# Key and value caches laid out by the host in the order in which the attention reads them

## The edit

The host hands over the caches in another layout. The 896 wanted positions come first, in the order of the kernel's seven tiles. Keys are transposed, so that a row of DRAM is one head dimension and its 896 wanted positions lie together (3584 bytes); values lie so that a partition's seven rows of 256 are together (7168 bytes). Each pair of units has one key load and one value load for ten, 32 loads in all for 160. The transposes (`pe_smp_t`) and the copies (`dve_smp_k`) are gone, and with them their semaphores; the scores read the loaded tile. Masks, tile order and buffer places of the cache tiles stay as they were.

```diff
-    cache_k = din("cache_k_d", [4, 2048, 1024])
-    cache_v = din("cache_v_d", [4, 2048, 1024])
+    cache_k = din("cache_k_d", [4, KC, 128, 2048])
+    cache_v = din("cache_v_d", [4, 4, 128, 16, 256])
...
-    c_kt = [at("c_kt%d" % i, 58624 + i * 1792, [128, 896], BF16) for i in range(2)]
-    c_k = [at("c_k%d" % i, 111232 + i * 7168, [128, 7, 256], BF16) for i in range(2)]
+    c_kt = [at("c_kt%d" % i, 111232 + i * 7168, [128, 2, 896], BF16) for i in range(2)]
...
-            for cache, dst in ((cache_k, c_k[j % 2]), (cache_v, c_v[j % 2])):
-                o = int(cache[s].offset) + q * 256
-                for t in range(4):
-                    src = bass.AP(cache.tensor, o + t * 1024, [[16 * 1024, 32], [512 * 1024, 3], [1, 256]])
-                    e.dma_start(out=dst[t * 32:(t + 1) * 32, 0:3, :], in_=src).then_inc(d_ck[j % 2], 16)
-                src = bass.AP(cache.tensor, o + 1536 * 1024, [[1024, 128], [128 * 1024, 4], [1, 256]])
-                e.dma_start(out=dst[:, 3:7, :], in_=src).then_inc(d_ck[j % 2], 16)
+            src = bass.AP(cache_k.tensor, int(cache_k[s, 2 * q].offset), [[2048, 128], [128 * 2048, 2], [1, 896]])
+            e.dma_start(out=c_kt[j % 2], in_=src).then_inc(d_ck[j % 2], 16)
+            e.dma_start(out=c_v[j % 2], in_=cache_v[s, q, :, 0:7, :]).then_inc(d_ck[j % 2], 16)
...
-                if m % 6 == 0 and m < NSET:
-                    pe_smp_t(e, m // 6)
-                elif m % 6 == 4 and m < NSET:
+                if m % 6 == 4 and m < NSET:
                     pe_smp_s(e, m // 6)
...
-            if n % 6 == 3 and n < NSET:
-                dve_smp_k(e, n // 6)
...
-    def pe_smp_t(e, u):
...
-        for tile in range(7):
-            m = e.transpose(psB[:, tile * 128:(tile + 1) * 128], c_k[j % 2][:, tile, u % 2 * 128:u % 2 * 128 + 128], ident_b)
-        m.then_inc(p_ckt, 1)
-
-    def dve_smp_k(e, u):
...
-        e.tensor_copy(out=c_kt[u % 2], in_=psB[:, 0:896]).then_inc(v_ckt, 1)
...
     def pe_smp_s(e, u):
...
-        e.wait_ge(v_ckt, u + 1)
+        j = u // 2
+        if u % 2 == 0:
+            e.wait_ge(d_ck[j % 2], 32 * (j // 2 + 1))
...
-            e.matmul(psF[:, 6, tile * 24:tile * 24 + 24], lhsT=c_kt[u % 2][:, tile * 128:(tile + 1) * 128], rhs=q, start=True, stop=True)
+            e.matmul(psF[:, 6, tile * 24:tile * 24 + 24], lhsT=c_kt[j % 2][:, u % 2, tile * 128:(tile + 1) * 128], rhs=q, start=True, stop=True)
```

More of the change, by code:

```diff
@@ L429, in build_program @@
     v_nm = sem("v_nm")
-    p_ckt = sem("p_ckt")
-    v_ckt = sem("v_ckt")
     p_cs = sem("p_cs")
@@ L2868, in dve_att_n @@
         e.tensor_tensor(out=oT[w * 512][num, c, :], in0=psF[num, 4 + st % 2, :], in1=t_nf[num], op=ALU.mult).then_inc(v_nm, 1)
-    def pe_smp_t(e, u):
[L2873 to L2877, removed]
-        for tile in range(7):
-            m = e.transpose(psB[:, tile * 128:(tile + 1) * 128], c_k[j % 2][:, tile, u % 2 * 128:u % 2 * 128 + 128], ident_b)
-        m.then_inc(p_ckt, 1)
-    def dve_smp_k(e, u):
-        e.wait_ge(p_ckt, u + 1)
-        if u >= 2:
-            e.wait_ge(p_cs, u - 1)
-        e.tensor_copy(out=c_kt[u % 2], in_=psB[:, 0:896]).then_inc(v_ckt, 1)
     def pe_smp_s(e, u):
@@ L3176, in _prep_inputs @@
     shared["ropet"] = np.ascontiguousarray(np.concatenate([rt[:, :, perm], rt[:, :, T:]], 2))
+    used = np.concatenate([16 * (32 * t_ + pidx % 32) + pidx // 32 for t_ in range(3)] + [np.arange(1536, 2048)])
+    rows = np.concatenate([used, np.setdiff1d(np.arange(2048), used)])
     per_core = []
@@ L3191, in _prep_inputs @@
         m["state_in"] = np.ascontiguousarray(sg.transpose(0, 2, 1, 3))
-        m["cache_k_d"] = np.asarray(inp["cache_k"], f)[4 * c:4 * c + 4].reshape(4, 2048, 1024)
-        m["cache_v_d"] = np.asarray(inp["cache_v"], f)[4 * c:4 * c + 4].reshape(4, 2048, 1024)
+        ck = np.asarray(inp["cache_k"], f)[4 * c:4 * c + 4].reshape(4, 2048, 1024)
+        m["cache_k_d"] = np.ascontiguousarray(ck[:, rows].transpose(0, 2, 1).reshape(4, KC, 128, 2048))
+        cv = np.asarray(inp["cache_v"], f)[4 * c:4 * c + 4].reshape(4, 2048, 1024)
+        m["cache_v_d"] = np.ascontiguousarray(cv[:, rows].reshape(4, 16, 128, 4, 256).transpose(0, 3, 2, 1, 4))
         per_core.append(m)
```

## What the kernel has to compute

```python
DIL_WINDOWS = (128, 512, 2048)
DIL_DILATIONS = (1, 4, 16)

def dilated_group_sample(q, k_ctx, v_ctx, dil, steps, wb):
    T = q.shape[1]
    idx = wb + np.arange(T)[:, None] - dil * np.arange(steps + 1)[None, :]
    valid = idx >= 0
    idx = np.maximum(idx, 0)
    kg = k_ctx[:, idx]
    vg = v_ctx[:, idx]
    s = jnp.einsum('bthe,btjhe->bhtj', q, kg) * DIL_SCALE
    p, lse = masked_softmax(s, jnp.asarray(valid)[None, None])
    o = jnp.einsum('bhtj,btjhe->bthe', p, vg.astype(jnp.float32))
    return o, lse.transpose(0, 2, 1)
```

## Where the time went without the edit

| what | us or share |
|---|---|
| device time, median of 2 | 3244.62 us |
| the profiled execution's own time | 3252.96 us |
| its span on the slowest core (core 1) | 3251.4 us |
| spans of the 8 cores | 3228.0 to 3251.4 us |
| TensorE busy over the span | 2870.6 us (88%) |
| mean granted TensorE clock, the 8 cores | 0.955 to 0.960 |
| software queue's packets, 2300 to 2700 us | 31808, 18.36 MB, 35.6% of 16 DMA engines |
| SyncE's hardware queue there | 70657 packets, 35.08 MB, 37.2% |
| query loads there, issue to landing, median | 4.0 and 4.6 us |
| cache loads, issue to landing, median | 3.7 to 9.4 us |

### Profiler output for the unedited kernel

How to read it: one execution, slowest core, us unless ns; L and a number is a source line. 1 busy time by engine, 2 the same in 40 slices (tenths; PEclk the granted TensorE clock), 3 DMA queues, 4 the chain that set the end, 5 groups by cost and what they waited for, 6 DMA issues and landing times.

```text
span 3251.4 us, 55721 instructions; the slowest of 8 cores (3228.0 to 3251.4 us)
## 1 busy us (share of the span) xinstructions
PE 2870.6 (88%) x19492; PEld 1604.6 (49%) x19492; DVE 1382.4 (43%) x2548; ACT 1184.3 (36%) x1953; POOL 526.2 (16%) x718
## 2 busy tenths in 40 slices
PE   3999999899779999987689999979677777999997
PEld 1445665344434456653234466634366653444664
DVE  1124425666452243254111342476466657313426
ACT  1222222656553124134421152230177767322313
POOL 0011110111111111013300000055622210000000
PEclk9999999999989999999999999989898998999998
DMA  7667865355638777574545444553598850444671
GB/s 136 132 120 121 143 118 83 53 78 78 104 83 144 125 121 141 106 126 159 157 77 83 73 67 76 86 111 89 117 167 155 166 88 1 72 71 79 124 117 53
DMA packets 228669, 341.47 MB, mean 105 GB/s; under 512 B 82528, under 2 KB 163840, under 8 KB 228144
## 3 DMA queue, kind: packets, MB, share of 16 engines
q0 software_dynamic: 108880, 236.69, 45.9%
q1 hardware_dynamic: 119520, 101.23, 11.1%
HBM read 523.42 MB, written 51.10 MB: 177 GB/s over the span
## 4 chain that ended last, share of the span: by engine, by line
PE 70%; DMA 13%; issue 5%; DVE 5%; ACT 5%; SPq 2%; POOL 1%; DVEq 0%; ACTq 0%; POOLq 0%
PE psF L954 18%; PE psF L959 18%; PE psF L986 16%; DMA t_qz<-qscr 4%; DMA kscr<-k_st 4%; PE psF L1008 2%; DMA qscr<-q_st 2%; PE psF L1581 2%; PE psF L1509 1%; DMA x<-xin 1%; PE psF L2478 1%; PE psF L2749 1%; PE psF L1400 1%; DVE q_s L2540 1%; PE psF L2964 1%
## 5 line engine op out<-in xcount | busy, mean ns | idle before, releaser
L954 PE MATMUL psF<-f_h,f_wup 128*128 128x512 bf16 (+2 forms) x3520 | 696.3, 340 | 24.7 <-DMA f_wup<-w_up 7.1
L959 PE MATMUL psF<-f_h,f_wup 128*128 128x512 bf16 (+2 forms) x3520 | 690.9, 339 | 15.0 <-DVE f_g L1169 15.0
L1169 DVE TENSOR_TENSOR f_g<-psF,f_sa 128x512 bf16<-128x512 f32 (+2 forms) x440 | 258.7, 588 | 907.5 <-PE psF L959 852.7
L986 PE MATMUL psF<-f_g,f_wdn 128*128 128x512 bf16 (+2 forms) x2992 | 541.4, 343 | 8.8 <-DVE f_g L1169 7.6
L1103 ACT ACTIVATE f_sa<-psF 128x512 f32<-128x512 f32 (+2 forms) x440 | 225.8, 514 | 838.0 <-PE psF L954 816.7
L959 PEld LDWEIGHTS psF<-f_h,f_wup 128*128 128x128 bf16 x3520 | 345.6, 98 | 289.4 <-issue 21.8
L954 PEld LDWEIGHTS psF<-f_h,f_wup 128*128 128x128 bf16 x3520 | 339.6, 98 | 297.9 <-issue 40.7
L986 PEld LDWEIGHTS psF<-f_g,f_wdn 128*128 128x128 bf16 x2992 | 290.9, 98 | 252.7 <-issue 12.8
L662 DVE SCALAR_TENSOR_TENSOR x<-psF,mods,x 128x512 f32<-128x512 f32 (+2 forms) x160 | 103.0, 644 | 378.6 <-PE psF L986 345.4
L869 POOL DMA_DIRECT2D f_wup<-w_up x176 | 93.8, 534 | 937.0 <-PE psF L959 849.4
L638 ACT ACTIVATE f_zq<-x 128x512 f32<-128x512 f32 (+2 forms) x140 | 76.6, 547 | 446.4 <-DVE x L662 373.0
(11 more groups left out here) (302 smaller groups left out, 3386.1 us busy)
## 6 DMA issues: line engine op xcount, KB each, us to landing
f_wup<-w_up POOLq DMA_DIRECT2D x176, 512.0 KB, 6.9
f_wdn<-w_dn POOLq DMA_DIRECT2D x64, 704.0 KB, 8.1
ada_w<-w_ada POOLq DMA_DIRECT2D x64, 512.0 KB, 6.9
qscr<-q_st SPq DMA_DIRECT2D x96, 128.0 KB
t_v<-vscr SPq DMA_DIRECT2D x16, 768.0 KB, 9.0
x<-xin SPq DMA_DIRECT2D x4, 2048.0 KB, 28.1
g_w<-w_in_v POOLq DMA_DIRECT2D x8, 1024.0 KB, 10.1
g_w<-w_in_r POOLq DMA_DIRECT2D x8, 1024.0 KB, 9.8
```

Source lines behind the costliest of these rows:

```text
L954: m = e.matmul(pa, lhsT=wt[:, 0, k, :], rhs=f_h[:, k, lo - h0:lo - h0 + n], start=(k == 0), stop=(k == KC - 1))
L959: m = e.matmul(pu, lhsT=wt[:, 1, k, :], rhs=f_h[:, k, lo - h0:lo - h0 + n], start=(k == 0), stop=(k == KC - 1))
L986: m = e.matmul(Y, lhsT=f_wdn[w % 2][:, kk, :], rhs=f_g[:, kk, lo - h0:lo - h0 + n], start=(kk == 0), stop=(kk == NJ - 1))
L1169: e.tensor_tensor(out=f_g[:, j, lo - h0:lo - h0 + n], in0=bank(2 + u % 2, n), in1=f_sa[u % 2][:, 0:n], op=ALU.mult).then_inc(v_g, 1)
```

## Forecast, written ahead of the run

The prediction took TensorE's waits in the attention stage, 53.9 us of them for query tiles, as the room to gain, with ScalarE next to its limit; 5 + 28 + 2 = 35 us off gave 3,210 us, between 3,192 and 3,236 us.

## Timing with the edit

New time over old: 1.0131, so slower.

The changed kernel is slower. Its median is 3299.41 us (3286.12 to 3434.8, 11 runs), and the kernel before has 3264.37 us in 10 runs that took turns with it (3243.0 to 3471.85). The time went up by a ratio of 1.0131, with a 95% interval of 1.0101 to 1.0162. The profiled execution took 3302.96 us; its slowest core, core 7, has a span of 3301.4 us, and the eight cores lie between 3262.0 and 3301.4 us.

The account below looks back on a forecast made before the run.

Parts of the forecast that it names:

- The work removed: Dilated attention stage: 224 transposes (some 12 us of TensorE) and 32 copies (19.8 us) go; perhaps 5 us on the path.
- Fewer packets, so half the DMA time: Attention stage cache loads: 28,672 packets become some 6,000, so the software queue's 35.6% of DMA time falls by half or more.
- Less DMA time, so earlier queries: Attention stage: small query loads land earlier, so some 28 of TensorE's 53.9 us of query waits go.
- waits beside the value tiles' short packets would remain: Attention stage: of the 53.9 us of query waits, those behind the value tiles' short packets stay; no separate size given.
- The rival that was named, long packets held ahead of a query load: Attention stage: one more microsecond in each of 64 steps gives 3,309 us; slower by over 2% was given chance 0.02.
- The stage's start: Start of the attention stage, waiting for query loads that share engines with twenty cache loads: may gain 2 us.
- ScalarE as the next limit: Attention stage: 8.4 us for a pair of steps without DMA wait, times 32, is 269 us; at most about 42 us gain.

## Review

### Why the prediction was wrong

The prediction was 3,210 us, from 3,192 to 3,236 us, 35 us below the 3244.62 us of the two runs known then. The kernel became slower by 1.31% (1.01 to 1.62%), 3299.41 us for 3264.37 us.

The main cause is the form of the new cache loads. One key load and one value load put 896 KB for a pair of attention units into the DMA engines within 1.25 us, in packets of 1.8 and 3.5 KB, just ahead of a query load that TensorE needs about one step later. Behind one such pair, with two query loads just issued, the DMA engines started no packet of their queue for 5.0 us, and TensorE then stood 4.89 us. On each core the waits for queries grew from between 46.0 and 53.9 us to between 73.4 and 98.3 us, and the attention stage from 307.4 to 346.5 us in the mean. Leaving the loads out took the changed kernel's stage to 271.1 us and the kernel before's to 273.5 us, so that the loads cost 75 us where they had cost 34. Putting back only the old form of the loads (ten for a pair, 448 and 512 byte packets), with no transposes and no copies, brought the time to 0.9987 of before (0.9966 to 1.0008). Most of the loss came where a gain was expected: behind the pairs that go out away from the value tiles' loads the waits of a core grew from 9.6 to 36.5 us in the mean, behind the six beside them only from 31.8 to 35.2 us.

Step by step:

- **The work removed (5 us of the sum).** That transposes and copies lie mostly off the path was right, and the size was high: with no cache loads in either kernel the stage without them was 2.4 us shorter and the whole no shorter (3205.9 us in the mean of the cores, 3204.4 us with them), and with the old form of loads the time did not change measurably. TensorE and VectorE gave up 20.5 and 19.8 us of busy time, but TensorE's limit was its waits.
- **Fewer packets, so half the DMA time (28 us of the sum). This is the step that failed first.** The prediction let the software queue's DMA time fall by half or more with the number of packets; no row gave the 28 us. The packets did fall, from 28672 to 6144, but the DMA time went with the bytes: 1883 us of engine time became 1688 us, a tenth less, and the queue's share fell from 35.6 to 30.3%. Longer packets saved far less than their number says: the values' half of the bytes went from half of the 1883 us, some 941, to 637 us of engine time, the keys' half rose to 1051 us. The Trainium skill (DMA: Bandwidth & Descriptors, Specifications) puts the smallest transfer for full rate at 512 bytes; by it the 512 byte packets were already long enough. The trace agrees for the packets of 1792 bytes, which wrote 7.0 bytes for each ns where those of 512 wrote 7.8, and not in full for those of 3584 bytes, which wrote 11.5.
- **Less DMA time, so earlier queries (the same 28 us).** This failed too, and it gave the sign. DMA share fell in the windows read, from 0.82 and 0.92 to 0.71 and 0.69, while the waits rose. What a small urgent load waits for is not the engines' average load but what is queued at the moment of its issue: two query loads issued at 2406.57 and 2407.07 us, just behind a pair, saw 250 packets of the key load and 34 of the value load start before the first of their own at 2411.75 us. The ten old issues took GpSimd some 6 us and so metered the bytes; the prediction gave that spacing no value. It did say that waits beside the value tiles' short packets would remain, and they did (31.8 and 35.2 us in the mean of the cores); but then only 9.6 us of the kernel before's query waits stood behind other pairs, so that 28 us could not be had there even with loads that cost nothing.
- **The rival that was named, long packets held ahead of a query load, was right in kind and half of the matter.** It was priced at one microsecond in each of 64 steps, 3,309 us. Measured, it is no small cost in each step but a stall behind each pair of loads: on core 7 thirteen of 4.05 to 7.17 us, some 23 us apart, 76.8 us together. Another 17.29 us of that core's 98.3 us stand at the stage's end, where the 2048 KB of the output weights follow the last pair by 0.5 us. That 3,309 us lies near the measured 3299.41 us is luck. Packet length and burst share the loss: cutting the loads into eight pieces with the packets unchanged gave back 24 of 39 us of the stage (ratio 1.0037), and short packets in two loads about 17 us on four cores. The Trainium skill (DMA: Bandwidth & Descriptors, Queues, rings and completion order) says that each DMA engine goes round the queues that have work and takes a whole packet from one before it turns to the next. The trace agrees in that two queues with work did not alternate row by row of the packet records: 250 rows of one load, some 16 for each of the 16 engines, started before one of the other queue; how many of those rows make one of the rule's packets no run shows. That short packets alone helped, and that with long packets unchanged it helped to cut the loads and to issue a quarter of a pair for each step (stage 307.3 us), have one reading that fits both: less DMA time, or fewer bytes, stands ahead of a query load at its issue. It is argued and not measured by itself.
- **The stage's start (2 us of the sum).** No gain shows: TensorE's first wait for queries took 23.1 us in the mean of the eight cores after, and 21.4 us before.
- **ScalarE as the next limit (the 42 us cap).** Without the loads the kernel before's stage took 273.5 us, against the 269 us that was worked out from one pair of steps. The bound was good, but a load in the new form could not reach it, and neither could one that issued a quarter of a pair for each step, at 307.3 us. Of the 273.5 us some 9 to 13 are a wait behind the output weights, which no form of the cache loads touches.

The granted clock is read as a consequence. It is 0.84 from 2400 to 2500 and from 2500 to 2600 us after (core 7) for 0.89 and 0.91 before (core 1), and 0.98 in the first of these windows on core 6 with the cache loads left out. From 2670 to 2680 us, where TensorE of core 7 did nothing, it was 0.50, the lower of its two levels (1.2 and 2.4 GHz). The first products after a stall of 7.17 us took 1.01 us for five in place of 0.60, and the two main groups of products in the stage were busy 5.8 and 5.6 us longer than before (87.8 and 85.6 us for 82.0 and 80.0). With the cache loads left out the mean clock of the cores is 0.958 to 0.964, for 0.946 to 0.952 with them.

In the best forms tried the loads still cost 34 to 36 us of the stage. Most of that stands at one place: behind the six pairs that go out beside a chunk's value tiles the waits are 5.3 us a pair in the kernel before and 5.5 us where a quarter of a pair went out for each step, and about half a microsecond there with the cache loads left out, which makes some 29 us (an estimate, six times the difference). What stays open is how much of it goes if the two streams are moved apart, or with a longer lead of the query loads (a third buffer); neither was tried.

### What to carry to other kernels

A bulk load shares its DMA engines with every small load that an engine is about to wait for. Before coalescing it, look at what is issued within the next microsecond and how much time that has to land; a slow chain of small issues may be the pacing that keeps it on time. The Trainium skill (DMA: Bandwidth & Descriptors, Rules for kernel authors) advises to coalesce many small transfers into one; here ten loads of 48 and 256 KB made into two of 448 KB with longer packets took the stage from 310.1 to 346.5 us with the same products in both, though the DMA engines had less to do, so the measurement decides against it where a small load with little slack runs beside. Count what longer packets save by the records of the packets there are, not by their number. And sort the waits by what went out just before them: a total, or the longest wait, put down to one cause what here had three (cache loads alone, cache loads beside value tiles, output weights).

### What the runs showed of the hardware that was not expected

- Two query loads on the hardware queue, of 64 and 128 KB, were issued at 2382.49 and 2383.01 us, while two casting loads of 448 KB stood on the software queue since 2381.72 and 2382.41. TensorE could go on with them at 2394.62 us only, some 12 us later, where the median query load lands in about 4 us. The average DMA share was below its earlier level, so no average showed it.
- Behind a pair of bulk loads the DMA engines started 284 packets of cache data from the software queue and none of the hardware queue for 5.0 us, with two query loads issued on the latter.
- SyncE itself was held in the issue of a query load for 7.78 us; such an issue takes 0.46 us otherwise. In the changed kernel 49 query issues in the stage, over the eight cores, took more than 2.5 us, and all 49 stood right behind a value tile's load of 384 byte packets.
- One load of 2048 KB (the output weights) has 8 to 13 us of TensorE waits behind it in either kernel, also with the cache loads left out; on one core of the changed kernel, 0.5 us behind a pair of cache loads, it was 17.3 us.
- Casting packets of 512, 1792 and 3584 bytes took 66, 256 and 311 ns in the mean: 7.8, 7.0 and 11.5 bytes written for each ns. The packets of 1792 bytes moved no more for their time than those of 512.
